# Side-by-side low tokens in the up projections of three feed-forward layers

## The chip, the cores and the metric

The kernel runs on one core of a Trainium2 chip, in one launch. The metric is device microseconds. Of three runs the median before the change is 1688.56 us (1686.68 to 1689.14). TensorE does the matrix products, VectorE and ScalarE the work on elements, GpSimd some of the preparation, SyncE issues the weight loads. The engines run beside each other, each through its own queue in order, and meet at semaphores.

## The reference

Two transformer blocks over 256 tokens of 1024 features, the first with four layers of mixer and feed-forward, the second with one; all in 32-bit floats. The change touches the feed-forward layers:

```python
def rmsnorm(x, g):
    xf = x.astype(jnp.float32)
    y = xf * lax.rsqrt(jnp.mean(xf * xf, axis=-1, keepdims=True) + EPS) * g.astype(jnp.float32)
    return y.astype(x.dtype)
...
def conv_gated_ffn(xn, w_up, conv_w, conv_b, w_down):
    h = causal_depthwise_conv(xn @ w_up, conv_w, conv_b)
    a, g = jnp.split(h, 2, axis=-1)
    return (jax.nn.silu(g) * a) @ w_down
...
        # in the second block
        gate, up = jnp.split(rms_norm(x, g_ffn[i]) @ w_ffn_in[i], 2, axis=-1)
        x = x + (jax.nn.silu(gate) * up) @ w_ffn_out[i]
```

`w_up` is 1024 x 5632 and `w_down` 2816 x 1024; the convolution has three taps along the tokens, per feature.

## The kernel before

**High and low parts.** Every product of 32-bit floats is made of three products in a shorter format. An operand is cut into a high part (a rounding copy) and a low part (the operand less its high part), and high times high, high times low and low times high are added up in PSUM. A weight tile of 128 x 2048 is loaded by SyncE into one of four buffers `raw`; ScalarE makes the high part `whi` (`cut_hi`), VectorE the low part `wlo` (`cut_lo`), three buffers each. The high part of a tile may be written when TensorE has used the tile three before it; the low part waits for the high part, TensorE for the low part, the next load for the low part that frees its buffer. Token parts are `xh` and `xl` for the normalised input, `oh` and `ol` for the gated product.

**A feed-forward layer** (`ffn_pe`, `ffn_act`, `ffn_dve`) goes over 11 blocks of 256 hidden features. Block b has a first up tile (s = 0), a second up tile (s = 1) and the down tile of block b - 2, in this order, so blocks 0 and 1 have no down tile, and the last two down tiles follow block 10. An up tile is 48 products of 256 token columns: 8 depth tiles, 2 feature halves m, 3 products. Both halves m share a PSUM bank of 512 columns; banks 0 to 3 are used in turn by two blocks, so that the up products of a block may start once the values of two blocks before are read. A down tile is 24 products of 512 columns into banks 4 to 7.

**Layers 2, 3 and 4** (the five feed-forward layers are numbered from 0; 4 is that of the second block; `RAW` lists the three) start the up products on tokens not yet scaled by their norm. The row scale is made beside them, and VectorE multiplies it into the values as it reads them out of PSUM (the event `up_scaled`, buffer `up_scaled()` in `arena`). In layers 2 and 3 three taps follow, two instructions each for s = 0 and s = 1: the first tap on ScalarE (`tap2`), the others on VectorE (`tap1`, `up_out`); layer 4 has none. Then ScalarE takes the silu, VectorE multiplies (`gated`), ScalarE makes `oh` and VectorE `ol`, and the down tile may run.

**The order of VectorE's queue** in a settled block is written out in `ffn_dve`: the low part of the down tile, the gated product and its low part for the block before, the low part of the next block's first up tile, the two scalings, eight instructions of taps, the low part of the next second up tile. ScalarE's in `ffn_act`: high part of the down tile, silu, `oh`, high part of the next first up tile, taps, high part of the next second up tile. Small preparation work (hooks) is spread over chosen blocks; `PREP_BANKS` names blocks that wait for one.

Line 107 of the profile is the helper of every product, 113 that of ScalarE, 119 of products and sums of two tensors, 125 of the taps on VectorE.

Of the kernel before, what the change touches and what calls it, by code (L numbers as in the profile page):

```python
# [247 lines left out]
class Net:  # L248
    def __init__(self, nc, A, out, stack):
# [11 lines left out]
        self.xh = sb("xh", [P, KT, T], F32R)  # L261
        self.xl = sb("xl", [P, KT, T], F32R)
# [14 lines left out]
        self.B = [stack.enter_context(nc.psum_tensor(f"ps{i}", [P, 512], F32)) for i in range(8)]  # L277
# [90 lines left out]

    def feat_major_pair(self, pe, w, bank, st):

        for k in range(KT):
            if st in self.RAW and k == 2:
                self.raw_turn_pe(pe, st, 1, 1)
# [193 lines left out]
    def raw_scale_pe(self, pe, st):  # L567
        for t in range(2):
            pe.wait_ge(*self.on("scaled", st, t))
            ins = pe.matmul(self.B[3][:, t * P:(t + 1) * P], self.nones[:, :], self.diag(st)[:, t, :], start=True, stop=True)  # L570
        ins.then_inc(*self.up("r_turned", st))
# [142 lines left out]
    def ffn_pe(self, pe, l, hook=None):  # L714
        st = f"ffn{l}"
        raw = st in self.RAW
        for blk in range(NB + 2):
            if blk < NB:
                for s in range(2):
                    w = self.tile(pe, "up", l, s, blk)  # L720
                    if raw and blk == s == 1:
                        pe.wait_ge(*self.on("r_out", st))
                    if raw and blk >= 2:
                        pe.wait_ge(*self.on("up_scaled", l, blk - 2, s))
# [8 lines left out]
                    if blk == s == 0:  # L733
# [11 lines left out]
            if blk >= 2:  # L745
                b = blk - 2
                w = self.tile(pe, "dn", l, b)
                pe.wait_ge(*self.on("ol_ffn", l, b))
                self.into_residual(pe, w, 2 * (b % 3), ("dn", l, b), st, b == 0, b == NB - 1)

    def ffn_act(self, ac, l, hook=None):
        raw = f"ffn{l}" in self.RAW
        for blk in range(NB + 2):
# [17 lines left out]
            if blk < NB:  # L771
                self.cut_hi(ac, ("up", l, 1, blk))
            if raw and blk == 0:
                ac.wait_ge(*self.on("r_turned", f"ffn{l}"))
                ac.activation(self.raw_scale(), self.B[3][:, 0:256], ACT_F.Copy).then_inc(*self.up("r_out", f"ffn{l}"))
            if hook:
                hook(blk)
            if blk < NB and l < 4:
# [4 lines left out]
                for s in range(2):  # L783
                    ac.wait_ge(*(self.on("up_scaled", l, blk, s) if raw else self.on("tile", "up", l, s, blk)))
# [4 lines left out]
                    ins.then_inc(*self.up("tap2", l, blk, s))  # L789
            if blk >= 2:  # L790
                self.cut_hi(ac, ("dn", l, blk - 2))

    def ffn_dve(self, dv, l, nxt, hook=None):
        st = f"ffn{l}"
        raw = st in self.RAW
        for blk in range(NB + 2):
# [22 lines left out]
            if raw and blk < NB:  # L819
                for s in range(2):  # L820
                    dv.wait_ge(*self.on("tile", "up", l, s, blk))
                    dv.wait_ge(*self.on("r_out", st))
                    if blk:
# [2254 lines left out]
```

## Time and profile before

| | |
|---|---|
| median of three runs | 1688.56 us |
| profiled execution, whole | 1687.84 us |
| its span | 1686.1 us |
| TensorE busy | 1645.1 us (98%) |
| VectorE busy | 1173.7 us (70%) |
| ScalarE busy | 913.3 us (54%) |
| weight loads, 1 MB each, issue to landing | about 5 us |

The span is the time between the profile's first and last instruction. Engines are PE (TensorE), DVE (VectorE), ACT (ScalarE), POOL (GpSimd). Products on TensorE overlap, so their pace is the distance between starts, and not the duration that a row gives. In a view of stretches each row has the stretch, its length, the busy time of PE, PEld (the weight load into TensorE), DVE, ACT and POOL with instructions, then TensorE's granted clock as a share of full speed, the DMA share and GB/s. In brackets at the end of a row in order of time stands how long the engine was idle before it, and what ended that.

### The profile page before, as it was taken

To read this page: it belongs to the slowest core of one execution; us is meant where nothing else is said; L and a number is where in the kernel's file an instruction comes from. 1 tells how busy PE (TensorE), PEld (TensorE's weight loads), DVE (VectorE), ACT (ScalarE), POOL (GpSimd) and SP (SyncE) were. 2 spreads that over 40 slices of the span, in tenths; PEclk is the share of its full clock that TensorE was granted. 3 is DMA by queue.
4 is the path that set the end of the run, shared out by engine and by line. 5 is a ranking of instruction groups with operands and counts; after the bars stand their busy time and mean duration, and the time that the engine had idled before them with its cause. 6 is when DMAs were issued, how large, how long until landed. Compare 5 with 4: busy or idle time off the path is not lost.

```text
span 1686.1 us, 29843 instructions
## 1 busy us (share of the span) xinstructions
PE 1645.1 (98%) x12800; PEld 1515.0 (90%) x12800; DVE 1173.7 (70%) x1639; ACT 913.3 (54%) x1231; POOL 319.5 (19%) x377
## 2 busy tenths in 40 slices
PE   7999999999999998999999999999999999999998
PEld 7988999898999987899998888999988898899998
DVE  5556779757786679578777565788786776665555
ACT  5555544554557777455555555555544755544344
POOL 1211799601380010000000111210007200000000
PEclk9999999999999999999999999999999999999999
DMA  7435556554555553445554533755545622555551
GB/s 250 147 125 172 191 175 229 183 199 131 198 173 200 189 192 122 160 167 195 181 194 134 172 125 114 221 193 195 180 165 162 199 103 92 173 187 184 191 180 46
DMA packets 203396, 286.20 MB, mean 170 GB/s; under 512 B 6432, under 2 KB 162272, under 8 KB 203264
## 3 DMA queue, kind: packets, MB, share of 16 engines
q1 hardware_dynamic: 197584, 272.25, 48.2%
q0 software_dynamic: 2224, 5.75, 1.4%
q10 hardware_dynamic: 3456, 6.29, 1.0%
q8 instruction: 101, 1.65, 0.4%
q14 instruction: 31, 0.25, 0.0%
HBM read 279.03 MB, written 5.24 MB: 169 GB/s over the span
## 4 chain that ended last, share of the span: by engine, by line
PE 89%; DVE 6%; ACT 2%; issue 1%; POOL 1%; DMA 0%; ACTq 0%; SPq 0%; POOLq 0%; DVEq 0%
PE ps L107 88%; DVE wlo L119 2%; PE ps L110 2%; ACT whi L113 1%; ACT arena L113 1%; DVE xres L119 1%; DVE arena L119 1%; POOL sm L119 0%; DVE xl L125 0%; DVE arena L125 0%; DVE ol L119 0%; ACT xh L113 0%; DVE arena L137 0%; DVE arena L128 0%; DVE sm L122 0%
## 5 line engine op out<-in xcount | busy, mean ns | idle before, releaser
L119 DVE TENSOR_TENSOR wlo<-raw,whi 128x2048 fp32r<-128x2048 f32 (+2 forms) x259 | 602.2, 2331 | 212.9 <-ACT whi L113 212.7
L107 PE MATMUL ps<-xh,whi 128*128 128x256 f32 x2296 | 655.3, 285 | 1.7 <-DVE wlo L119 1.2
L107 PE MATMUL ps<-xh,wlo 128*128 128x256 f32 x2296 | 649.4, 283 | 0.0
L107 PE MATMUL ps<-xl,whi 128*128 128x256 f32 x2296 | 649.4, 283 | 0.0
L113 ACT ACTIVATE whi<-raw 128x2048 fp32r<-128x2048 f32 (+2 forms) x259 | 490.9, 1899 | 205.9 <-PE ps L107 202.6
L107 PEld LDWEIGHTS ps<-xh,whi 128*128 128x128 f32 x2296 | 439.3, 191 | 9.3 <-issue 4.0
L107 PEld LDWEIGHTS ps<-xl,whi 128*128 128x128 f32 x2296 | 439.5, 191 | 2.0 <-issue 0.2
L107 PEld LDWEIGHTS ps<-xh,wlo 128*128 128x128 f32 x2296 | 439.4, 191 | 0.1
L107 PE MATMUL ps<-whi,oh 128*128 128x512 f32 (+1 forms) x640 | 247.8, 387 | 0.7 <-ACT arena L113 0.7
L107 PE MATMUL ps<-wlo,oh 128*128 128x512 f32 (+1 forms) x640 | 246.1, 385 | 0.0
L107 PE MATMUL ps<-whi,ol 128*128 128x512 f32 (+1 forms) x640 | 245.6, 384 | 0.0
L119 POOL TENSOR_TENSOR sm<-sm,mhalf 128x1 f32<-128x1 f32 (+1 forms) x24 | 19.8, 829 | 920.5 <-DVE sm L122 919.6
L113 ACT ACTIVATE arena<-ps 128x512 f32<-128x512 f32 (+4 forms) x176 | 77.3, 456 | 147.7 <-PE ps L107 136.3
L107 PEld LDWEIGHTS ps<-whi,oh 128*128 128x128 f32 (+1 forms) x640 | 117.7, 184 | 25.3 <-issue 1.3
L107 PEld LDWEIGHTS ps<-whi,ol 128*128 128x128 f32 (+1 forms) x640 | 117.6, 184 | 24.6
L107 PEld LDWEIGHTS ps<-wlo,oh 128*128 128x128 f32 (+1 forms) x640 | 117.8, 184 | 21.8
L113 ACT ACTIVATE oh<-arena 128x512 fp32r<-128x512 f32 (+2 forms) x68 | 41.6, 612 | 172.9 <-DVE arena L119 172.7
L107 PE MATMUL ps<-arena 128*32 128x63 f32 (+9 forms) x1726 | 94.6, 259 | 13.8 <-issue 4.4
L119 DVE TENSOR_TENSOR arena<-arena 128x512 f32<-128x512 f32 (+5 forms) x156 | 93.7, 618 | 19.6 <-ACT arena L113 17.5
L113 ACT ACTIVATE arena<-arena 128x384 f32<-128x384 f32 (+3 forms) x151 | 86.3, 578 | 36.2 <-DVE arena L125 33.9
L107 PE MATMUL ps<-whi,xh 128*128 128x512 f32 (+1 forms) x272 | 100.2, 368 | 0.9 <-DVE xl L125 0.9
L107 PEld LDWEIGHTS ps<-arena 128*32 128x32 f32 (+3 forms) x1726 | 75.2, 140 | 27.4 <-issue 10.8
(154 smaller groups left out, 1758.8 us busy)
## 6 DMA issues: line engine op xcount, KB each, us to landing
raw<-in_ffn_w_up SPq DMA_DIRECT2D x88, 1024.0 KB, 5.1
raw<-in_ffn_w_down SPq DMA_DIRECT2D x44, 1024.0 KB, 4.8
raw<-in_sb_w_qkv SPq DMA_DIRECT2D x23, 1024.0 KB, 5.3
raw<-in_w_ffn_in SPq DMA_DIRECT2D x22, 1024.0 KB, 5.0
raw<-in_w_in SPq DMA_DIRECT2D x19, 1024.0 KB, 5.0
raw<-in_w_ffn_out SPq DMA_DIRECT2D x11, 1024.0 KB, 4.8
raw<-in_sb_w_o SPq DMA_DIRECT2D x8, 1024.0 KB, 4.9
raw<-in_sg_w_in SPq DMA_DIRECT2D x8, 1024.0 KB, 5.2
```

Source lines behind the costliest of these rows:

```text
L107: return NOP if self.e is None else self.e.matmul(*a, **k)
L110: return NOP if self.e is None else self.e.transpose(*a, **k)
L113: return NOP if self.e is None else self.e.activation(*a, **k)
L119: return NOP if self.e is None else self.e.tensor_tensor(*a, **k)
```

## The change

In layers 2, 3 and 4 high and low tokens lie side by side (`xhl`). For each depth tile and half, the high weights make one product with all 512 columns, and the low weights one of 256 columns onto the left half. High and low sums thus stand side by side in a bank; each half m has a bank of its own, a block uses banks 0 to 3, and the next block's up products wait for the reading of this one's (`up_sum`). ScalarE copies the right half to SBUF (`up_low`), VectorE adds the left half to it (`up_sum`) and then multiplies the row scale in, in place (`up_scaled`). In block 0 both sums are ordered ahead of both scalings. The row scale's bank becomes 4, and two hooks move to block 1 and to bank 7.

```diff
@@ -258,8 +258,8 @@
         self.whi = [sb(f"whi{i}", [P, 2048], F32R) for i in range(NHL)]
         self.wlo = [sb(f"wlo{i}", [P, 2048], F32R) for i in range(NHL)]
         self.x = sb("xres", [P, 2, D])
-        self.xh = sb("xh", [P, KT, T], F32R)
-        self.xl = sb("xl", [P, KT, T], F32R)
+        self.xhl = sb("xhl", [P, KT, 2 * T], F32R)
+        self.xh, self.xl = self.xhl[:, :, 0:T], self.xhl[:, :, T:2 * T]
...
-        self.B = [stack.enter_context(nc.psum_tensor(f"ps{i}", [P, 512], F32)) for i in range(8)]
+        self.ps = stack.enter_context(nc.psum_tensor("ps", [P, 8, 512], F32))
+        self.B = [self.ps[:, i, :] for i in range(8)]
...
+    def feat_wide(self, pe, w, s, st=None):
+
+        for k, m in [(k, m) for k in range(KT) for m in range(2)] if st else [(k, m) for m in range(2) for k in range(KT)]:
+            if st and m == 0:
+                if k == 2:
+                    self.raw_turn_pe(pe, st, 1, 1)
+                pe.wait_ge(*self.on("xl", st, k))
+            bank, c = self.B[2 * s + m], slice(m * P, (m + 1) * P)
+            pe.matmul(bank[:, :], w[0][:, k, c], self.xhl[:, k, :], start=k == 0, stop=False, skip_group_check=True)
+            ins = pe.matmul(bank[:, 0:256], w[1][:, k, c], self.xh[:, k, :], start=False, stop=k == KT - 1, skip_group_check=True)
+        return ins
...
-            ins = pe.matmul(self.B[3][:, t * P:(t + 1) * P], self.nones[:, :], self.diag(st)[:, t, :], start=True, stop=True)
+            ins = pe.matmul(self.B[4][:, t * P:(t + 1) * P], self.nones[:, :], self.diag(st)[:, t, :], start=True, stop=True)
...
-                    if raw and blk == s == 1:
-                        pe.wait_ge(*self.on("r_out", st))
-                    if raw and blk >= 2:
-                        pe.wait_ge(*self.on("up_scaled", l, blk - 2, s))
+                    if raw and blk >= 1:
+                        pe.wait_ge(*self.on("up_sum", l, blk - 1, s))
...
+                    if raw:
+                        ins = self.feat_wide(pe, w, s, st if blk == s == 0 else None)
+                    elif blk == s == 0:
...
+                if raw and b == 0:
+                    pe.wait_ge(*self.on("r_out", st))
+                    if hook:
+                        pe.wait_ge(*self.on("prep_out", l, 1))
                 self.into_residual(pe, w, 2 * (b % 3), ("dn", l, b), st, b == 0, b == NB - 1)
+    def up_low_act(self, ac, l, blk, s):
+
+        ac.wait_ge(*self.on("tile", "up", l, s, blk))
+        if blk:
+            ac.wait_ge(*(self.on("up_out", l, blk - 1, s) if l < 4 else self.on(("silu", "gated")[s], l, blk - 1)))
+        ac.activation(self.up_scaled()[:, 2 * s:2 * s + 2, :], self.ps[:, 2 * s:2 * s + 2, 256:512], ACT_F.Copy).then_inc(*self.up("up_low", l, blk, s))
...
+            if raw and blk < NB:
+                self.up_low_act(ac, l, blk, 0)
             if raw and blk == 0:
+                self.up_low_act(ac, l, 0, 1)
                 ac.wait_ge(*self.on("r_turned", f"ffn{l}"))
-                ac.activation(self.raw_scale(), self.B[3][:, 0:256], ACT_F.Copy).then_inc(*self.up("r_out", f"ffn{l}"))
+                ac.activation(self.raw_scale(), self.B[4][:, 0:256], ACT_F.Copy).then_inc(*self.up("r_out", f"ffn{l}"))
...
                 for s in range(2):
+                    if raw and blk and s:
+                        self.up_low_act(ac, l, blk, 1)
                     ac.wait_ge(*(self.on("up_scaled", l, blk, s) if raw else self.on("tile", "up", l, s, blk)))
                     up = self.up_scaled()[:, 2 * s:2 * s + 2, :] if raw else self.up_bank(blk, s)
                     for m in range(2):
                         ins = ac.activation(c[:, 2 * s + m, :], up[:, m, :], ACT_F.Identity,
                                             scale=self.conv_col(l, blk, 2, s, m), bias=self.conv_col(l, blk, 3, s, m))
                     ins.then_inc(*self.up("tap2", l, blk, s))
+            elif 0 < blk < NB:
+                self.up_low_act(ac, l, blk, 1)
...
             if raw and blk < NB:
-                for s in range(2):
-                    dv.wait_ge(*self.on("tile", "up", l, s, blk))
-                    dv.wait_ge(*self.on("r_out", st))
-                    if blk:
-                        dv.wait_ge(*(self.on("tap2", l, blk - 1, s) if l < 4 else self.on(("silu", "gated")[s], l, blk - 1)))
-                    dv.tensor_tensor(self.up_scaled()[:, 2 * s:2 * s + 2, :], self.up_bank(blk, s),
-                                     self.raw_scale().unsqueeze(1).to_broadcast([P, 2, 256]), ALU.mult).then_inc(*self.up("up_scaled", l, blk, s))
+                for what, s in (("sum", 0), ("sum", 1), ("scale", 0), ("scale", 1)) if blk == 0 else (("sum", 0), ("scale", 0), ("sum", 1), ("scale", 1)):
+                    u, halves = self.up_scaled()[:, 2 * s:2 * s + 2, :], self.ps[:, 2 * s:2 * s + 2, :]
+                    if what == "sum":
+                        dv.wait_ge(*self.on("up_low", l, blk, s))
+                        dv.tensor_tensor(u, halves[:, :, 0:256], u, ALU.add).then_inc(*self.up("up_sum", l, blk, s))
+                    else:
+                        dv.wait_ge(*self.on("up_sum", l, blk, s))
+                        dv.wait_ge(*self.on("r_out", st))
+                        dv.tensor_tensor(u, u, self.raw_scale().unsqueeze(1).to_broadcast([P, 2, 256]),
+                                         ALU.mult).then_inc(*self.up("up_scaled", l, blk, s))
...
         def at(blk):
-            if blk == 4:
-                pe.wait_ge(*self.on("up_out", 3, 3, 0))
+            if blk == 1:
                 pe.wait_ge(*self.on("pe_in1"))
-                b = self.B[2]
...
-            if blk == 4:
+            if blk == 1:
                 dv.wait_ge(*self.on("pe_turned"))
-                dv.tensor_copy(v["PE_T"], self.B[2][:, 0:32].rearrange("p (a b) -> p a b", b=16)).then_inc(*self.up("prep_out", 3, 4))
...
-        ps, b = self.nsa_views()["PS"], self.B[2]
+        ps, b = self.nsa_views()["PS"], self.B[7]
 
         def at(blk):
-            if blk == 2:
-                pe.wait_ge(*self.on("up_scaled", 4, 1, 0))
+            if blk == 1:
                 pe.wait_ge(*self.on("p_in"))
...
-PREP_BANKS = {(0, 2): 1, (3, 5): 4, (4, 3): 2, **{(1, b + 1): b for b in range(1, 5)}}
+PREP_BANKS = {(0, 2): 1, **{(1, b + 1): b for b in range(1, 5)}}
```

On VectorE, in a settled block of layer 2, from the low part of the gated product on, before:

```order
L119 TENSOR_TENSOR ol<-arena,oh 128x512
L119 TENSOR_TENSOR wlo<-raw,whi 128x2048
L119 TENSOR_TENSOR arena<-ps,arena 128x512 x2
L125 SCALAR_TENSOR_TENSOR arena<-arena,cv 128x255 x4
L125 SCALAR_TENSOR_TENSOR arena<-arena,cv 128x254 x4
L119 TENSOR_TENSOR wlo<-raw,whi 128x2048 x2
L119 TENSOR_TENSOR arena<-arena 128x512
```

and with the change (`arena<-ps,arena` is a sum now, `arena<-arena` behind it a scaling, the last row the gated product):

```order
L119 TENSOR_TENSOR ol<-arena,oh 128x512
L119 TENSOR_TENSOR wlo<-raw,whi 128x2048
L119 TENSOR_TENSOR arena<-ps,arena 128x512
L119 TENSOR_TENSOR arena<-arena 128x512
L119 TENSOR_TENSOR arena<-ps,arena 128x512
L119 TENSOR_TENSOR arena<-arena 128x512
L125 SCALAR_TENSOR_TENSOR arena<-arena,cv 128x255 x4
L125 SCALAR_TENSOR_TENSOR arena<-arena,cv 128x254 x4
L119 TENSOR_TENSOR wlo<-raw,whi 128x2048 x2
L119 TENSOR_TENSOR arena<-arena 128x512
```

Two scalings became sum, scaling, sum, scaling, in the same place of the queue, ahead of the taps.

On ScalarE, from the making of `oh` to the next silu of the same layer, before:

```order
L113 ACTIVATE oh<-arena 128x512
L113 ACTIVATE whi<-raw 128x2048
L113 ACTIVATE arena<-arena,cv 128x256 x4
L113 ACTIVATE whi<-raw 128x2048 x2
L113 ACTIVATE arena<-arena 128x512
```

and with the change:

```order
L113 ACTIVATE oh<-arena 128x512
L113 ACTIVATE whi<-raw 128x2048
L113 ACTIVATE arena<-ps 128x512
L113 ACTIVATE arena<-arena,cv 128x256 x2
L113 ACTIVATE arena<-ps 128x512
L113 ACTIVATE arena<-arena,cv 128x256 x2
L113 ACTIVATE whi<-raw 128x2048 x2
L113 ACTIVATE arena<-arena 128x512
```

The low tokens' copy of the first half stands before ScalarE's four taps, that of the second half between its taps of the first half and those of the second.

## Rows read from the trace of the kernel before

**Rows 1.** The page's first part: busy us, share of the span, instructions.
```profile
PE 1645.1 (98%) x12800; PEld 1515.0 (90%) x12800; DVE 1173.7 (70%) x1639; ACT 913.3 (54%) x1231; POOL 319.5 (19%) x377
```

**Rows 2.** TensorE in order of time, layer 2: start us, duration us, engine, line, instruction.
```profile
837.31 0.28 PE L107 MATMUL ps<-xh,whi 128*128 128x256 f32 x1
...
848.83 0.40 PE L107 MATMUL ps<-whi,oh 128*128 128x512 f32 x1
...
854.29 0.28 PE L107 MATMUL ps<-xh,whi 128*128 128x256 f32 x1
```

**Rows 3.** VectorE in order of time, one block of layer 3.
```profile
1081.25 2.29 DVE L119 TENSOR_TENSOR wlo<-raw,whi 128x2048 fp32r<-128x2048 f32 x1 [1.11 <-ACT whi L113]
1083.46 1.28 DVE L119 TENSOR_TENSOR arena<-ps,arena 128x512 f32<-128x512 f32 x2
1085.30 3.44 DVE L125 SCALAR_TENSOR_TENSOR arena<-arena,cv 128x255 f32<-128x255 f32 x8 [0.56 <-ACT arena L113]
1088.66 4.49 DVE L119 TENSOR_TENSOR wlo<-raw,whi 128x2048 fp32r<-128x2048 f32 x2
...
1094.45 0.69 DVE L119 TENSOR_TENSOR ol<-arena,oh 128x512 fp32r<-128x512 f32 x1 [0.70 <-ACT oh L113]
1096.25 2.29 DVE L119 TENSOR_TENSOR wlo<-raw,whi 128x2048 fp32r<-128x2048 f32 x1 [1.11 <-ACT whi L113]
```

**Rows 4.** ScalarE in order of time, the same block.
```profile
1084.17 2.08 ACT L113 ACTIVATE arena<-arena,cv 128x256 f32<-128x256 f32 x4 [2.96 <-DVE arena L119]
1086.16 3.70 ACT L113 ACTIVATE whi<-raw 128x2048 fp32r<-128x2048 f32 x2
```

**Rows 5.** Busy us by stretch: a block of layer 2, one of layer 4.
```profile
838.59:855.57 16.98, 16.98 (x122) 16.02 (x121) 12.61 (x15) 8.98 (x10) 0.00 (x0) 1.00 0.57 186
...
1523.21:1540.19 16.98, 16.98 (x122) 16.02 (x121) 9.46 (x8) 6.90 (x5) 0.00 (x0) 1.00 0.55 186
```

**Rows 6.** Groups by form, whole span: busy us, mean ns of one, idle before.
```profile
L119 DVE TENSOR_TENSOR arena<-ps,arena 128x512 f32<-128x512 f32 x98 | 65.6, 685 | 28.3 <-PE ps L107 20.6 <-ACT arena L113 7.1
L119 DVE TENSOR_TENSOR arena<-arena 128x512 f32<-128x512 f32 x67 | 55.6, 831 | 0.1
...
L113 ACT ACTIVATE arena<-ps 128x512 f32<-128x512 f32 x60 | 34.6, 600 | 88.0 <-PE ps L107 80.5 <-PE ps L110 7.4
...
L113 ACT ACTIVATE arena<-ps 128x256 f32<-128x256 f32 x30 | 9.8, 375 | 30.2 <-PE ps L107 27.9 <-PE ps L110 2.4
```

**Rows 7.** VectorE in order of time: the scalings of blocks 0, 1, 2, layer 2.
```profile
741.58 1.29 DVE L119 TENSOR_TENSOR arena<-ps,arena 128x512 f32<-128x512 f32 x2 [1.16 <-ACT arena L113]
...
754.40 1.28 DVE L119 TENSOR_TENSOR arena<-ps,arena 128x512 f32<-128x512 f32 x2
...
767.20 1.28 DVE L119 TENSOR_TENSOR arena<-ps,arena 128x512 f32<-128x512 f32 x2
```

**Rows 8.** TensorE in order of time: the last down tile starts, layers 2 and 3.
```profile
910.67 0.39 PE L107 MATMUL ps<-whi,oh 128*128 128x512 f32 x1
...
1227.40 0.39 PE L107 MATMUL ps<-whi,oh 128*128 128x512 f32 x1
```

**Rows 9.** VectorE in order of time, layer 3: blocks 0, 5 and 7.
```profile
1057.85 1.29 DVE L119 TENSOR_TENSOR arena<-ps,arena 128x512 f32<-128x512 f32 x2 [1.16 <-ACT arena L113]
...
1133.65 5.37 DVE L125 SCALAR_TENSOR_TENSOR arena<-arena,cv 128x255 f32<-128x255 f32 x6 [0.36 <-ACT arena L113]
...
1166.36 0.16 DVE L137 CAST sm<-sm 128x3 f32<-128x3 int32 x1
...
1168.26 3.24 DVE L125 SCALAR_TENSOR_TENSOR arena<-arena,cv 128x255 f32<-128x255 f32 x8
```

**Rows 10.** GpSimd in order of time beside block 5 of layer 3.
```profile
1136.08 2.84 POOL L122 TENSOR_SCALAR arena<-arena 128x1024 f32<-128x1024 f32 x1
```

**Rows 11.** Busy us in two stretches of the third mixer, columns as in rows 5.
```profile
655.00:669.00 14.00, 8.47 (x416) 7.58 (x417) 13.77 (x22) 8.55 (x21) 0.00 (x0) 1.00 0.49 171
669.00:674.00 5.00, 5.00 (x188) 4.75 (x185) 5.00 (x8) 3.51 (x10) 0.00 (x0) 0.66 0.17 59
```

More of the change, by code:

```diff
@@ L367, in feat_major @@
         return ins
+    def feat_wide(self, pe, w, s, st=None):
[8 more added lines that the diff above has]
+        return ins
     def feat_major_pair(self, pe, w, bank, st):
         for k in range(KT):
-            if st in self.RAW and k == 2:
-                self.raw_turn_pe(pe, st, 1, 1)
             pe.wait_ge(*self.on("xl", st, k))
@@ L732, in ffn_pe @@
                         self.raw_turn_pe(pe, st, 0, 1)
-                    if blk == s == 0:
+                    if raw:
+                        ins = self.feat_wide(pe, w, s, st if blk == s == 0 else None)
+                    elif blk == s == 0:
                         ins = self.feat_major_pair(pe, w, self.B[0], st)
@@ L2045, in at @@
         def at(blk):
-            if blk == 4:
-                pe.wait_ge(*self.on("up_out", 3, 3, 0))
+            if blk == 1:
                 pe.wait_ge(*self.on("pe_in1"))
-                b = self.B[2]
+                b = self.B[7]
                 pe.transpose(b[:, 0:16], v["PST"][0:16, 0, :], self.ident[0:16, 0:16])
@@ L2069, in at @@
         def at(blk):
-            if blk == 4:
+            if blk == 1:
                 dv.wait_ge(*self.on("pe_turned"))
-                dv.tensor_copy(v["PE_T"], self.B[2][:, 0:32].rearrange("p (a b) -> p a b", b=16)).then_inc(*self.up("prep_out", 3, 4))
+                dv.tensor_copy(v["PE_T"], self.B[7][:, 0:32].rearrange("p (a b) -> p a b", b=16)).then_inc(*self.up("prep_out", 3, 1))
             if blk == 5:
@@ L2864, in at @@
         def at(blk):
-            if blk == 2:
+            if blk == 1:
                 ac.wait_ge(*self.on("p_turned"))
-                ac.activation(self.oh[:, 6:8, :], self.B[2][:, :].rearrange("p (a b) -> p a b", b=256), ACT_F.Copy).then_inc(*self.up("oh", "p"))
+                ac.activation(self.oh[:, 6:8, :], self.B[7][:, :].rearrange("p (a b) -> p a b", b=256), ACT_F.Copy).then_inc(*self.up("oh", "p"))
         return at
@@ L2871, in at @@
         def at(blk):
-            if blk == 2:
+            if blk == 1:
                 dv.wait_ge(*self.on("oh", "p"))
-                dv.tensor_tensor(self.ol[:, 6:8, :], self.B[2][:, :].rearrange("p (a b) -> p a b", b=256), self.oh[:, 6:8, :].bitcast(F32),
-                                 ALU.subtract).then_inc(*self.up("prep_out", 4, 2))
+                dv.tensor_tensor(self.ol[:, 6:8, :], self.B[7][:, :].rearrange("p (a b) -> p a b", b=256), self.oh[:, 6:8, :].bitcast(F32),
+                                 ALU.subtract).then_inc(*self.up("prep_out", 4, 1))
         return at
```

## Prediction

> **What bounds the kernel now.** I read the first part of the page, then the order of time on TensorE, VectorE and ScalarE through one feed-forward block, then the groups by form. The page has TensorE busy for 98% of the span [rows 1], so at first sight only TensorE's pace counts. In a settled block of layer 2 its products run without a gap: the first up product starts at 837.31, the first down product at 848.83, the next block's first up product at 854.29 [rows 2]. That is 96 up products of 256 columns in 11.52 us, 0.1200 us each, 24 down products of 512 columns in 5.46 us, 0.2275 us each, and 16.98 us for a block.
>
> The number that decides stands on VectorE. Where it runs behind TensorE it goes as fast as its own chain lets it: in layer 3, low part to low part, 1081.25 to 1096.25, is 15.00 us for a block [rows 3]. So VectorE's queue has 1.98 us of slack in a block, although it is busy for only 12.61 of 16.98 us [rows 5]: the rest is waits for ScalarE inside the chain. The reader should see in rows 3 that after the two scalings at 1083.46 the taps start only at 1085.30, because ScalarE's own taps, four in a row from 1084.17 [rows 4], come between.
>
> **TensorE's part.** For each of 8 depth tiles and 2 halves, three 256-column products become one of 512 and one of 256: 0.2275 + 0.1200 = 0.3475 us for 0.3600, if the mixed pair keeps these paces; no row shows the mix. 0.0125 us times 32 is 0.40 us a block, so 16.58 us, and 4.4 us in each of three layers of 11 blocks. At best the change is therefore worth 13.2 us. The paces say that a product costs its columns at the 2.4 GHz level (256 more columns cost 0.1075 us) and about 0.013 us besides. The Trainium skill, "TensorE: Matmul & The Clock Gate", section "Wait — 56ns, not 53.3ns?", gives that extra as only about 2.5 ns. By it a merged pair saves 2.5 ns, an estimated 0.9 us a layer in place of 4.4; the trace has the larger value, and the sum goes by the trace.
>
> **VectorE's and ScalarE's part.** Let c be what the change adds to VectorE's chain in one block of the layers with taps. The nearest durations: a product of PSUM with SBUF 685 ns, ScalarE's 512-column read of PSUM 600 ns [rows 6]. In rows 3 and 4 a dependent instruction starts 0.71 us after the start of the 0.68 us product it waits for (1083.46 to 1084.17), two such products take 1.28 us, so an independent one follows after 0.61. ScalarE's two taps of a half let VectorE go on 1.13 us after their start (1084.17 to 1085.30); four occupy it for 1.99, so the next instruction after two can start 1.0 after them. From the start of the first sum:
> the first scaling at 0.71, since it needs the sum; ScalarE's taps of the first half at 1.42; ScalarE's copy of the second half's low tokens at 2.42, since it is queued behind those taps; its 0.60 done and seen at 3.05, where VectorE's second sum starts; the second scaling at 3.76; VectorE's taps at 4.37. Before, they came 1.84 after the first scaling: 2.53 more. ScalarE's taps of the second half start at 4.47 and free VectorE's at 5.60; the first half's two taps (eight take 3.36, 0.42 each) fill only 4.37 to 5.21, so 0.39 is lost again. c = 2.92. The loop becomes 17.92 us, over TensorE's 16.58: VectorE sets the pace.
>
> Queued behind the second sum's new wait are the scaling, the eight taps, the low parts of the next two weight tiles and the gate product; TensorE waits for those low parts. ScalarE's low copies of the first half hide in VectorE's 1.11 us wait and low part before the first sum. The new wait of TensorE for the sum of the block before (one set of up banks in place of two) falls beside the same chain; once it is late, the later limit is the low part of the second up tile. VectorE does not wait for TensorE in turn: by the same walk the second up tile is done some 5 us before its sum is reached. Weight loads keep their order; they follow the low parts, and none is added. One layout for both token parts and one for all banks move no instruction, and TensorE's wait for the row scale, put off from the second up tile to the first down tile, is met long before: nothing for these.
>
> **The ledger of a layer, along VectorE.** Layer 2: the scalings of block 0 start at 741.58, those of block 1 12.82 later, of block 2 12.80 later [rows 7]. In block 0 the change orders both sums ahead of both scalings, in time that VectorE waits anyway; I take 0.3 for ScalarE's copy ahead of the row scale, and no c. Then 12.82 to block 1's first sum, 12.80 + c to block 2's, 8 times 17.92 to block 10's, and from there to the end of the last low part of the gated product: 1083.46 to 1094.45 and 0.69 more, less one weight tile's low part of 2.20 (the last block has one in place of two), 9.48 + c [rows 3]. Sum: 741.88 + 12.82 + 15.72 + 143.36 + 12.40 = 926.2. The last down tile needs it and starts at 910.67 today [rows 8]: 15.5 us later.
> Layer 3: from 1057.85 [rows 9] the same 0.3 + 184.3 gives 1242.5 for a last down tile that starts at 1227.40 [rows 8], 15.1 later. Two stalls that slack hides today come on top: GpSimd's work at 1136.08 [rows 10], during which six taps take 5.37 us in place of 2.5 at 0.42 each, and the position products from 1166.36 to 1168.26 [rows 9]. I take 2.0 and 1.5 of their 2.9 and 1.9, as each lies partly in waits: 18.6 in all.
> Layer 4: no taps, VectorE busy for 9.46 of 16.98 us [rows 5], 2.6 us of sums and dependences more still fits under 16.58; TensorE's gain stays, -4.4. The two hooks that move to block 1 add one short copy and one 0.68 us product there; both lie in blocks that are already late or have room, so nothing.
> 15.5 + 18.6 - 4.4 = +29.7.
> The profiled execution took 1687.84 us, its span of 1686.1 and 1.7 around it; 1687.84 + 29.7 = 1717.5. It lies 0.7 below the median of the runs, so I say 1718.
>
> **Bounds.** c counts 20 times. ScalarE's read of 256 columns took 375 ns and an SBUF product averages 831 ns over the whole kernel [rows 6]. With 0.375 for the copy (0.23 less) and three dependent steps of 0.64 in place of 0.71, c is about 2.5; with 0.83 in place of 0.68 for all four products about 3.5. I take 2.92, as the forms of this very stage show it. That is -9 and +12 us, so 1709 to 1730 for this case by itself; GpSimd's share moves it by 2 more.
>
> **Rivals.**
> *The chain stays hidden (faster).* VectorE's busy time rises by four products' net 1.3 us to about 14 of 16.58, so by busy shares nothing is late. Then the 13.2 us come through: 1674.6. It decides if c is below 1.58, that is, if ScalarE's second copy did not stand behind the taps or the waits were free. Against it: the two sums and their dependences alone are 1.4, and the copy's queue the rest. 8%.
> *The chain about breaks even.* c near 2: layers 2 and 3 unchanged but for a few us, layer 4 gains 4.4: 1685 to 1692. Only with dependences much shorter than the 0.71 us shown. 4%.
> *The clock falls as well.* TensorE would idle 1.4 us in each late block. In the trace the clock was granted at 0.66 over 669 to 674, the lower level for part of it, after 14 us in which TensorE was busy for 8.47 [rows 11]; that cost 1.7 us. One such stretch a block outlasts the 1.4 idle by 0.3: with 18 late blocks some 5 us, 1723. TensorE would stay busy for 92% of a block, unlike before 669. In its section "A second HAM failure mode: psum-queue depth-cycling" the same page of the Trainium skill has a kernel whose short pauses between groups of products moved the clock back and forth. The trace bears it out only after far longer idling. 5%.
> *The wide product is no cheaper.* If the 512-column product paces at 0.24 or more beside the 256-column one, layer 4 gains nothing and the others, bound elsewhere, don't notice: 1722. 3%.
>
> **How the numbers follow.** The forecast has 80%, the rivals 8, 4, 5 and 3. Faster or slower by over 0.2%, 3.4 us, is what a measurement here can tell from no change. Faster 0.08, same 0.04, slower 0.88. The range is 1704 to 1731: the bounds of c, with 5 us more below, since the start and tail terms can shrink; the two slower rivals lie in it, the faster one and the even one are left out.
>
> **What the profile would show.** In layers 2 and 3: blocks 17.9 us apart; idle time of TensorE before the second up tile, released by VectorE's low part; VectorE's second sum idle for about 1.7 us, released by ScalarE; the last down tile late by 3 us or more. In layer 4: blocks of 16.6 us without gaps. The forecast is wrong if the loop stays under 16.6 there, if ScalarE's second copy starts before the taps of the first half end, or if TensorE's wide pairs take other than 0.347 us.

## The result and the profile after

The changed kernel takes 1721.69 us (median of 4 runs, 1721.28 to 1724.22) where the kernel before takes 1688.73 beside it: a ratio of 1.0196, 95% interval 1.0182 to 1.0211. The forecast was 1718 in a range of 1704 to 1731. The profiled execution took 1721.72, its span 1720.0.

The page's first part, where [rows 1] stood, and its chain of what ended last by engine, first of the change, then of the kernel before:

```profile
PE 1647.6 (96%) x11744; PEld 1460.8 (85%) x11744; DVE 1218.1 (71%) x1705; ACT 943.8 (55%) x1297; POOL 320.7 (19%) x377
...
PE 67%; DVE 21%; ACT 8%; issue 3%; POOL 1%; DMA 0%; ACTq 0%; SPq 0%; POOLq 0%; DVEq 0%
```
```profile
PE 89%; DVE 6%; ACT 2%; issue 1%; POOL 1%; DMA 0%; ACTq 0%; SPq 0%; POOLq 0%; DVEq 0%
```

TensorE's busy time hardly differs, and VectorE is busy for 71% only. But VectorE and ScalarE now hold 29% of the chain, where they held 8%. So look at VectorE through one block of layer 2, low part to low part, as in [rows 3]:

```profile
768.65 2.29 DVE L119 TENSOR_TENSOR wlo<-raw,whi 128x2048 fp32r<-128x2048 f32 x1 [1.11 <-ACT whi L113]
770.86 0.68 DVE L119 TENSOR_TENSOR arena<-ps,arena 128x512 f32<-128x512 f32 x1
771.58 0.69 DVE L119 TENSOR_TENSOR arena<-arena 128x512 f32<-128x512 f32 x1
773.91 0.69 DVE L119 TENSOR_TENSOR arena<-ps,arena 128x512 f32<-128x512 f32 x1 [1.64 <-ACT arena L113]
774.63 0.69 DVE L119 TENSOR_TENSOR arena<-arena 128x512 f32<-128x512 f32 x1
775.24 0.87 DVE L125 SCALAR_TENSOR_TENSOR arena<-arena,cv 128x255 f32<-128x255 f32 x2
776.49 2.46 DVE L125 SCALAR_TENSOR_TENSOR arena<-arena,cv 128x255 f32<-128x255 f32 x6 [0.37 <-ACT arena L113]
778.86 4.49 DVE L119 TENSOR_TENSOR wlo<-raw,whi 128x2048 fp32r<-128x2048 f32 x2
783.27 0.69 DVE L119 TENSOR_TENSOR arena<-arena 128x512 f32<-128x512 f32 x1
784.65 0.69 DVE L119 TENSOR_TENSOR ol<-arena,oh 128x512 fp32r<-128x512 f32 x1 [0.70 <-ACT oh L113]
786.46 2.29 DVE L119 TENSOR_TENSOR wlo<-raw,whi 128x2048 fp32r<-128x2048 f32 x1 [1.11 <-ACT whi L113]
```

The loop is 786.46 - 768.65 = 17.81 us. The second sum waits 1.64 us for ScalarE. Why is seen on ScalarE in the same block, as in [rows 4]:

```profile
772.30 1.09 ACT L113 ACTIVATE arena<-arena,cv 128x256 f32<-128x256 f32 x2 [3.21 <-DVE arena L119]
773.30 0.57 ACT L113 ACTIVATE arena<-ps 128x512 f32<-128x512 f32 x1
775.36 1.09 ACT L113 ACTIVATE arena<-arena,cv 128x256 f32<-128x256 f32 x2 [1.49 <-DVE arena L119]
```

The copy of the second half's low tokens (773.30) runs only after the first half's taps (772.30), which wait for VectorE's first scaling. What TensorE waits for: total us, times, longest, in layer 2 (700 to 960), then in layer 3 (1040 to 1270):

```profile
PE ps L107 <- DVE wlo L119: 7.1, 8, 2.5
PE ps L107 <- DVE arena L119: 3.1, 2, 2.8
PE ps L107 <- DVE ol L119: 3.1, 1, 3.1
...
PE ps L107 <- DVE wlo L119: 9.8, 8, 3.7
PE ps L107 <- DVE ol L119: 3.1, 1, 3.1
PE ps L107 <- DVE arena L119: 3.0, 2, 2.8
```

Low weight parts that come late, the sums of the block before (`arena`), and once a layer the low part of the gated product ahead of the last down tile (`ol`): waits that the settled block of [rows 2] did not have; in the kernel before, TensorE waits 0.2 us in all for low parts from 700 to 890. The last down tile of layer 2 on TensorE, [rows 8] before:

```profile
925.75 0.77 PE L107 MATMUL ps<-whi,oh 128*128 128x512 f32 x1 [3.08 <-DVE ol L119]
926.31 0.63 PE L107 MATMUL ps<-wlo,oh 128*128 128x512 f32 x1
...
928.87 0.47 PE L107 MATMUL ps<-wlo,oh 128*128 128x512 f32 x1
```

It starts 15.1 us later than before, and its second to eighth products start 0.43 us apart in place of 0.2275: TensorE's clock is at its lower level there, 1.2 GHz (the granted clock stands under the last experiment).

To say where the time went, I take the last product of the same weight tile in both traces and note how much later it is. The columns of layers 2 and 3 end with the first weight tile behind the layer, that of the second mixer with the first tile of layer 4. All figures are us against the trace of before. The runs in the lower rows are those of the next section.

| kernel | before layer 2 | layer 2 | layer 3 | second mixer | layer 4 | whole |
|---|---|---|---|---|---|---|
| the change | +0.8 | +15.9 | +20.0 | -1.3 | -1.6 | +33.8 |
| four extra on VectorE | +5.3 | +15.6 | +18.8 | 0.0 | 0.0 | +39.7 |
| two extra | +1.8 | +2.9 | +4.4 | -1.5 | 0.0 | +7.6 |
| layer 4 only | +5.8 | 0.0 | 0.0 | -1.6 | -1.6 | +2.6 |
| early copy | +4.5 | +2.6 | +3.3 | -1.3 | -1.6 | +7.5 |
| early copy, grouped | +0.6 | -0.3 | +2.7 | -1.2 | -3.2 | -1.5 |
| reads in waits, grouped | +4.6 | -3.3 | -2.9 | -1.6 | -3.1 | -6.3 |
| reads in waits, alternating | +0.8 | -1.6 | -1.6 | -1.6 | -1.7 | -5.6 |
| the change, grouped | +1.9 | +15.8 | +19.9 | -1.3 | -3.2 | +33.2 |
| the change, wait filled | +1.7 | +14.9 | +19.3 | -1.3 | -1.4 | +33.2 |

(The columns leave out a few hundredths between layers.) Two columns are not the change's doing. Before layer 2 the programs are alike, and executions of one kernel differ there by several us, as the clock falls in the mixers in one and not in another; 29 runs of the kernel before beside one set of experiments spread from 1686.29 to 1693.35, and the twelve of the early copy lie in two groups, six up to 1690.13 and six from 1694.34, with their median between. And the -1.3 of the second mixer is a stretch at the lower level (clock 0.62 over 1419.50 to 1424.00) that the trace of before has and most others don't. A single profiled time is therefore read by its layers, and a median only with its interval.

### The profile page after: what moved, and what is told of

It reads as the page before. It is cut to its first block, busy times and chain, and to the rows that moved or that the text cites. A ratio compares the mean times of both kernels' runs of the same rounds, so it can differ in the third digit from the quotient of the medians.

```text
span 1720.0 us, 27823 instructions
## 1 busy us (share of the span) xinstructions
PE 1647.6 (96%) x11744; PEld 1460.8 (85%) x11744; DVE 1218.1 (71%) x1705; ACT 943.8 (55%) x1297; POOL 320.7 (19%) x377
## 4 chain that ended last, share of the span: by engine, by line
PE 67%; DVE 21%; ACT 8%; issue 3%; POOL 1%; DMA 0%; ACTq 0%; SPq 0%; POOLq 0%; DVEq 0%
PE ps L107 65%; DVE wlo L119 10%; DVE arena L119 5%; DVE arena L125 4%; ACT arena L113 4%; ACT whi L113 3%; PE ps L110 2%; POOL sm L119 1%; DVE xres L119 1%; DVE xhl L125 0%; DVE ol L119 0%; DVE sm L122 0%; DVE arena L137 0%; ACT xhl L113 0%; DVE arena L128 0%
## 5 line engine op out<-in xcount | busy, mean ns | idle before, releaser
L107 PE MATMUL ps<-xhl,whi 128*128 128x256 f32 (+2 forms) x3536 | 834.7, 320 | 24.9 <-DVE wlo L119 17.8
L107 PEld LDWEIGHTS ps<-xhl,whi 128*128 128x128 f32 (+1 forms) x3536 | 586.9, 191 | 86.4 <-DVE wlo L119 29.5
L107 PE MATMUL ps<-xhl,wlo 128*128 128x256 f32 x2296 | 648.9, 283 | 0.0
L107 PEld LDWEIGHTS ps<-xhl,wlo 128*128 128x128 f32 x2296 | 438.4, 191 | 1.1
L113 ACT ACTIVATE arena<-ps 128x512 f32<-128x512 f32 (+3 forms) x242 | 115.4, 491 | 173.1 <-PE ps L107 161.4
L107 PE MATMUL ps<-whi,xhl 128*128 128x512 f32 (+1 forms) x544 | 154.7, 366 | 1.0 <-DVE xhl L125 0.9
L119 DVE TENSOR_TENSOR arena<-arena 128x512 f32<-128x512 f32 (+4 forms) x222 | 139.2, 640 | 21.7 <-ACT arena L113 17.5
L107 PEld LDWEIGHTS ps<-whi,xhl 128*128 128x128 f32 x544 | 98.1, 189 | 18.0 <-DVE wlo L119 1.1
L119 DVE TENSOR_TENSOR arena<-ps,arena 128x512 f32<-128x512 f32 (+2 forms) x122 | 74.7, 627 | 47.6 <-ACT arena L113 44.5
L113 ACT ACTIVATE arena<-arena,cv 128x256 f32<-128x256 f32 x88 | 47.9, 594 | 95.5 <-DVE arena L119 95.5
```

The costliest lines, as they stand in the source:

```text
L107: return NOP if self.e is None else self.e.matmul(*a, **k)
L113: return NOP if self.e is None else self.e.activation(*a, **k)
L119: return NOP if self.e is None else self.e.tensor_tensor(*a, **k)
```

## The experiments

**VectorE's loop made as much longer, without the change.** In the kernel before, each scaled half is repeated twice in place, its maximum with itself; four more instructions a block in layers 2 and 3, each waiting for the one ahead of it.

```diff
                     dv.tensor_tensor(self.up_scaled()[:, 2 * s:2 * s + 2, :], self.up_bank(blk, s),
                                      self.raw_scale()...
+                    for j in range(2 if l < 4 else 0):
+                        u = self.up_scaled()[:, 2 * s:2 * s + 2, :]
...
+                        dv.tensor_tensor(u, u, u, ALU.max)...
```

> The kernel before with its old products and its two sets of banks; in layers 2 and 3 VectorE repeats each of the two scaled halves twice in place (the maximum of the value with itself, the same value), four instructions of 128x512 more a block, each waiting for the one ahead of it. Theory (VectorE's chain has 1.98 us of slack in a block, whatever TensorE's products cost): four dependent instructions of some 0.70 add 2.8 to the loop of 15.0, 0.8 over TensorE's 16.98, so blocks 17.8 apart, layer ends 15 to 18 us late each, and a time of 1712 to 1722, about that of the change. Rival (the banks or the wide products make the loss, VectorE is only 75% busy and takes four short instructions for nothing): within 3 us of the kernel before.

Measured: 1721.77 (1720.65 to 1727.54), ratio 1.0206, interval 1.0190 to 1.0222: the time of the change, with the old products and banks. VectorE in one block of layer 2:

```profile
845.38 2.29 DVE L119 TENSOR_TENSOR wlo<-raw,whi 128x2048 fp32r<-128x2048 f32 x1 [1.11 <-ACT whi L113]
847.59 0.69 DVE L119 TENSOR_TENSOR arena<-ps,arena 128x512 f32<-128x512 f32 x1
848.31 1.42 DVE L119 TENSOR_TENSOR arena<-arena 128x512 f32<-128x512 f32 x2
849.65 0.68 DVE L119 TENSOR_TENSOR arena<-ps,arena 128x512 f32<-128x512 f32 x1
850.36 1.42 DVE L119 TENSOR_TENSOR arena<-arena 128x512 f32<-128x512 f32 x2
...
862.90 2.29 DVE L119 TENSOR_TENSOR wlo<-raw,whi 128x2048 fp32r<-128x2048 f32 x1 [1.11 <-ACT whi L113]
```

The loop is 17.52 us, over TensorE's 16.98. So VectorE's chain alone makes a loss of this size. That the sums agree so closely is partly chance: up to block 3 this run loses 8.6 us in layer 2 and the change 6.7, and its later blocks lose less. Half the dose:

> As the run with four repeated instructions on VectorE, with half the dose: each scaled half repeated once, two dependent instructions more a block in layers 2 and 3 of the kernel before. Theory (slack of 1.98 us a block): 1.4 us more leave the loop at 16.4 under TensorE's 16.98; in settled blocks nothing, only the layers' starts and ends (where VectorE is last) give 1 to 3 us each, so 2 to 6 us over the kernel before. Rival (no threshold, each instruction on VectorE costs in proportion): half of the +33.7 of the full dose, about +17.

Measured: 1696.2, ratio 1.0048 (1.0035 to 1.0061), 8 us where 2 to 6 were expected. By layers +2.9 and +4.4, nearly all of it in one step at block 3, behind a wait of TensorE of 2.4 us for VectorE's low part; from there to the layer's end the delay stays the same to 0.02 us. So there is a threshold, and settled blocks take 1.4 us for nothing. But at a layer's start, where blocks have no down tile and VectorE's 12.8 us [rows 7] stand against 11.52 of products, the load shows. In layer 3 the clock falls behind that wait as well (0.62 over 1099.00 to 1103.50), which makes that step the larger one.

**The change in layer 4 alone.** Layers 2 and 3 keep the old products, banks and waits, and layer 3 its hook in block 4; the new layouts of tokens and banks stay.

```diff
+    WIDE = ("ffn4",)
-                    if raw:
+                    if wide:
                         ins = self.feat_wide(...)
```

> The change in layer 4 alone; layers 2 and 3 are those of the kernel before. Theory (all of the loss is made in the layers with taps, layer 4 gains 1.7): 1.7 us below the kernel before, so about 1687, with no half-rate stretch of the clock in layers 2 and 3. Rival (the layout of tokens and banks, the moved hooks or code loading cost something by themselves, since the changed kernel is 0.8 us late already before layer 2): at or above the kernel before.

Measured: 1688.12, ratio 0.9997 (0.9985 to 1.0009): too little to tell by time. By layers 0.0, 0.0 and -1.6: the layouts cost nothing, and layer 4, with its hook and banks as in the change, gains 1.6. Layer 3's moved hook is not in this run.

**The copy ahead of the taps.** One edit to the change, on ScalarE:

```diff
                 self.up_low_act(ac, l, blk, 0)
+                self.up_low_act(ac, l, blk, 1)
...
-                    if raw and blk and s:
-                        self.up_low_act(ac, l, blk, 1)
```

> One edit to the changed kernel: ScalarE's copy of the second half's low tokens stands right behind that of the first half, ahead of all four taps; VectorE's order stays. Theory (in layers 2 and 3 VectorE's chain sets the pace, and of the 2.8 us added to its loop about 1.4 are the two sums, the rest waits made by the copy's place behind the taps): the loop falls from 17.8 to about 16.4 us, under TensorE's 16.8, so the blocks of layers 2 and 3 run 16.8 apart without TensorE waiting, the half-rate stretches there go too, and the time is 1682 to 1688. Rival A (the half-rate stretches of TensorE's clock in these layers cost the time, and idle time only goes with them): still above 1710. Rival B (one set of up banks, TensorE waiting for the sums, is what costs): the sums come no later than before, but TensorE's wait for them stays, 1700 or more.

Measured: 1692.24 (1688.54 to 1698.22), ratio 1.0022 (1.0008 to 1.0036). 29 of the 33 us are gone by moving one copy in a queue, so rival A falls. But 1682 to 1688 was too hopeful: layers 2 and 3 still lose 2.6 and 3.3. VectorE in a settled block of layer 2:

```profile
853.11 2.29 DVE L119 TENSOR_TENSOR wlo<-raw,whi 128x2048 fp32r<-128x2048 f32 x1 [1.11 <-ACT whi L113]
855.32 0.68 DVE L119 TENSOR_TENSOR arena<-ps,arena 128x512 f32<-128x512 f32 x1
856.03 0.69 DVE L119 TENSOR_TENSOR arena<-arena 128x512 f32<-128x512 f32 x1
857.35 0.69 DVE L119 TENSOR_TENSOR arena<-ps,arena 128x512 f32<-128x512 f32 x1 [0.62 <-ACT arena L113]
...
869.90 2.29 DVE L119 TENSOR_TENSOR wlo<-raw,whi 128x2048 fp32r<-128x2048 f32 x1 [1.11 <-ACT whi L113]
```

ScalarE's copy, for which the second sum waits 0.62 us:

```profile
856.72 0.60 ACT L113 ACTIVATE arena<-ps 128x512 f32<-128x512 f32 x1 [3.17 <-PE ps L107]
```

16.79 us a block, and the 0.62 is now ScalarE waiting for TensorE: there TensorE sets the pace. What is left lies mostly at the layer's start, on TensorE as block 2 begins:

```profile
759.81 0.77 PE L107 MATMUL ps<-xhl,whi 128*128 128x512 f32 x1 [2.80 <-DVE arena L119]
```

That is rival B in small: the only bank set is not read yet, since blocks 0 and 1 have no down tile and VectorE is behind them. Right behind this wait the clock falls (0.53 over 759.40 to 763.00, in layer 3 0.55 over 1080.20 to 1084.00), so the half-rate stretches expected to go did not all go, and of the 4.3 us that TensorE falls back at this place in layer 2 some 1.5 are the clock's. Settled blocks then win part of it back.

**The products grouped**, on top of the early copy: in each half eight of 512 columns, then eight of 256.

```diff
             pe.matmul(bank[:, :], w[0][:, k, c], self.xhl[:, k, :], ...)
-            ins = pe.matmul(bank[:, 0:256], w[1][:, k, c], self.xh[:, k, :], ...)
...
+            elif k == KT - 1:
+                for j in range(KT):
+                    ins = pe.matmul(bank[:, 0:256], w[1][:, j, c], self.xh[:, j, :], ...)
```

> As the run with the early copy, and within one half of an up tile the eight 512-column products of the high weights go first, then the eight 256-column products of the low weights, where the changed kernel alternates them. Theory (a 512-column product that alternates with a 256-column one takes 0.236 to 0.240 us, one behind another of 512 only 0.2275 as in the down tile): a pair falls from 0.353 to 0.3475, a block of layer 4 from 16.79 to 16.6, and the time is 4 to 6 us below the early copy alone. Rival (the pair costs 0.353 in any order): the same time within 1 us, blocks of 16.8.

Measured: 1689.12, ratio 1.0007 (0.9997 to 1.0017), 3 us under the early copy where 4 to 6 were expected, and the two intervals overlap. By layers the gain in layer 4 goes from -1.6 to -3.2; in layer 2 some 1.5 of the step from +2.6 to -0.3 is the clock, which did not fall there in this run (1.00 over 755.00 to 765.00) behind the same wait of 2.8 us. The products themselves show the gain. TensorE in layer 4, first in the change, then in the kernel of the next experiment, whose rows take eight products together (start of the first, time to the end of the last):

```profile
1560.17 0.40 PE L107 MATMUL ps<-xhl,whi 128*128 128x512 f32 x1
1560.41 0.28 PE L107 MATMUL ps<-xhl,wlo 128*128 128x256 f32 x1
1560.52 0.40 PE L107 MATMUL ps<-xhl,whi 128*128 128x512 f32 x1
...
1561.23 0.40 PE L107 MATMUL ps<-xhl,whi 128*128 128x512 f32 x1
```

and the grouped one:

```profile
1548.18 1.98 PE L107 MATMUL ps<-xhl,whi 128*128 128x512 f32 x8
1549.99 1.11 PE L107 MATMUL ps<-xhl,wlo 128*128 128x256 f32 x8
1550.94 2.00 PE L107 MATMUL ps<-xhl,whi 128*128 128x512 f32 x8
...
1559.32 0.40 PE L107 MATMUL ps<-whi,oh 128*128 128x512 f32 x1
```

Alternating, three pairs take 1.06 us, 0.353 each, of which the wide product 0.24 (1560.17 to 1560.41). Grouped, the 32 pairs of a block take 1559.32 - 1548.18 = 11.14, 0.348 a pair; the first eight, at 1550.94 - 1548.18 = 2.76, are the fastest.

**The reads inside waits.** With grouped products and the second half's copy ahead of the taps, in layers 2 and 3: ScalarE's copy of the first half between silu and `oh`, VectorE's sum of it between the gated product and `ol`, its scaling behind `ol`.

```diff
                 ac.activation(self.gate_buf(b), gin, ACT_F.Silu)...
+                if raw and l < 4 and blk < NB:
+                    self.up_low_act(ac, l, blk, 0)
...
                 dv.tensor_tensor(p, ain, self.gate_buf(b), ALU.mult)...
+                if raw and l < 4 and blk < NB:
+                    self.up_read(dv, "sum", l, blk, 0)
                 dv.wait_ge(*self.on("oh_ffn", l, b))
                 dv.tensor_tensor(self.ol[...], p, self.oh[...], ALU.subtract)...
+                if raw and l < 4 and blk < NB:
+                    self.up_read(dv, "scale", l, blk, 0)
```

> The grouped products with the early copy, and in layers 2 and 3 the first half is read inside waits that VectorE has anyway: ScalarE's copy of its low tokens between silu and oh, VectorE's sum between the gated product and its low part (a wait of 0.70 us today), the scaling behind that low part (a wait of 1.11). Only sum and scaling of the second half then lengthen VectorE's chain. Theory (VectorE's chain and the late sums of block 1, for which block 2's products wait with one set of banks, are all that keeps the wide product's gain in layers 2 and 3 from showing): the chain is back at about 15 us, no wait of TensorE for sums at the layers' starts and no late last down tile, blocks of 16.6 in all three layers, 10 to 13 us under the kernel before: 1675 to 1678. Rival (what is left at the layers' starts and ends is due to something else, the order of products or the clock): 1685 or more.

Measured: 1678.79 (1676.94 to 1682.86), ratio 0.9948 (0.9935 to 0.9961): 9 us faster than the kernel before, the fastest here; 10 to 13 was expected. All three layers now gain about 3. VectorE in a block of layer 2:

```profile
846.51 0.69 DVE L119 TENSOR_TENSOR arena<-ps,arena 128x512 f32<-128x512 f32 x1 [0.99 <-ACT arena L113]
847.12 0.68 DVE L119 TENSOR_TENSOR ol<-arena,oh 128x512 fp32r<-128x512 f32 x1
847.72 0.68 DVE L119 TENSOR_TENSOR arena<-arena 128x512 f32<-128x512 f32 x1
848.83 2.29 DVE L119 TENSOR_TENSOR wlo<-raw,whi 128x2048 fp32r<-128x2048 f32 x1 [0.43 <-ACT whi L113]
852.10 0.69 DVE L119 TENSOR_TENSOR arena<-ps,arena 128x512 f32<-128x512 f32 x1 [0.97 <-ACT arena L113]
...
865.45 2.29 DVE L119 TENSOR_TENSOR wlo<-raw,whi 128x2048 fp32r<-128x2048 f32 x1 [0.43 <-ACT whi L113]
```

ScalarE's copy for the first of its sums:

```profile
845.88 0.60 ACT L113 ACTIVATE arena<-ps 128x512 f32<-128x512 f32 x1 [3.06 <-PE ps L107]
```

The loop is 16.62 us and has room: both sums wait about 1 us for a copy that itself waits for TensorE's products, 3.06 us here and 2.67 for the second. The wait for `oh` is gone, and of the one for `whi` 0.43 is left. TensorE's waits of 2.8 at block 2 and of 3.1 at the last down tile are gone too: in layer 2 no wait of its is over 0.7 us. So the rival falls, and the lost gain lay in VectorE's queue.

The same kernel with the products alternating as in the change:

> The kernel with the reads inside VectorE's waits, but 512- and 256-column products alternating as in the change. Theory (TensorE now sets the pace in all three layers, and the alternating pair costs 0.353 us, the grouped one 0.3475): blocks 16.8 in place of 16.6, 0.18 times some 30 blocks, so 5 us over that kernel, about 1684, still 4 under the kernel before. Rival (the order of products matters only in layer 4, since VectorE still sets the pace elsewhere): 2 us over it, 1681.

Measured: 1682.93 (1682.10 to 1684.18), ratio 0.9961 (0.9948 to 0.9974). The median is 4 us over the grouped one, but each set beside its own runs of the kernel before, 6.7 us are gained in place of 9.2, and the intervals overlap: time alone does not decide between the 5 expected and the rival's 2. The layers do. They gain 1.6, 1.6 and 1.7 in place of 3.3, 2.9 and 3.1, so the order of the products is worth some 1.5 us in each layer where TensorE sets the pace, layers 2 and 3 included. And where it doesn't, in the change with the products grouped and all reads as in the change:

> The changed kernel with one edit: within a half, the eight 512-column products go ahead of the eight 256-column ones; all reads stay where the change has them. Theory (in layers 2 and 3 VectorE's chain of 17.8 us sets the pace, so cheaper products there only lengthen TensorE's waits): nothing in layers 2 and 3, 1.5 to 2 us in layer 4, so about 1720, blocks 17.8 apart in layer 2. Rival (TensorE's price of the wide pair makes part of the loss in these layers): 5 us or more under the changed kernel, 1716 or less.

Measured: 1720.8 (1718.73 to 1721.14), ratio 1.0181 (1.0163 to 1.0199). Layers 2 and 3 stay at +15.8 and +19.9, layer 4 goes to -3.2: cheaper products are worth nothing under VectorE's chain.

**The wait filled.** The change, with twelve products that nobody reads ahead of the last down tile in layers 2 and 3:

```diff
+                if raw and l < 4 and b == NB - 2:
...
+                    for j in range(12):
+                        pe.matmul(self.B[0][:, :], self.xhl[:, j % KT, 0:P], self.xhl[:, (j + 1) % KT, :], ...)
```

> The changed kernel, with twelve products of 512 columns into a bank that is free by then, whose results nobody reads, ahead of the last down tile of layers 2 and 3, where TensorE waits 3.1 us for VectorE. Theory (the clock falls to the lower level in that tile because TensorE has idled right before it): the half-rate stretches at about 925 and 1263 us go, each gives back about 1.7, time about 3 us under the changed kernel, 1717 to 1720. Rival (the clock falls from the idling of the blocks before, whatever stands in the last wait): the stretches stay, and the time is that of the changed kernel or up to 2 us over it.

Measured: 1721.36, ratio 1.0201 (1.0186 to 1.0215): by time no difference. In the trace the clock stays up. Stretches of the last down tile (columns as in [rows 5], TensorE's granted clock third from the end), first of the change, then with the wait filled:

```profile
925.70:929.10 3.40, 3.35 (x8) 2.71 (x9) 2.39 (x2) 3.38 (x3) 0.00 (x0) 0.51 0.70 272
```
```profile
926.70:930.10 3.40, 3.36 (x15) 2.84 (x16) 2.40 (x2) 3.38 (x3) 0.00 (x0) 1.00 0.69 263
```

At 1.00 fifteen products start where eight did at 0.51. Up to the end of this tile layers 2 and 3 get 1.4 and 1.7 us shorter, about the 1.7 expected of each. But in the mixer behind, TensorE then waits longer for VectorE (1.3 us in place of 0.8, and 3.0 in place of 2.1), and 1.0 and 0.7 are left. So idling right before the tile is what brings the clock down there, and it costs the change 1.7 us in all.

## Why the prediction was right

**The bound and the mechanism** were right: VectorE's chain with ScalarE inside it took over from TensorE, although VectorE is busy for only 78% of such a block (13.92 of 17.81 us, row below). A loop made as much longer on VectorE alone makes the same loss; taking the copy's wait out of the queue undoes 29 of 33 us.

**The walk within c**, from the first sum, forecast against rows of the change: first scaling 0.71 and 0.72, ScalarE's taps 1.42 and 1.44, the second copy 2.42 and 2.44, the second sum 3.05 and 3.05, the second scaling 3.76 and 3.77, VectorE's taps 4.37 and 4.38. Only the last wait was smaller: from the start of the taps to the next low part 3.62 where 3.36 + 0.39 = 3.75 was taken. c = 17.81 - 15.00 = 2.81 for 2.92. Durations of the same form in the same stage, [rows 3, 4], were worth more than the bounds of 2.5 and 3.5 around them.

**The ledger.** It forecast how late each last down tile starts. In layer 2 that is 925.75 - 910.67 = 15.1 us, less the 0.8 from before the layer 14.3, where 15.5 was forecast: ten blocks with c smaller by 0.11 make 1.1 of the difference. In layer 3 it is 1262.47 - 1227.40 = 35.1, less the 16.7 from before the layer 18.4, where 18.6 was forecast. So close a hit is luck: c was smaller there too, and GpSimd's share was taken too small by 0.9. The clock, which the forecast had at nothing, then adds 1.6 and 1.7 us within these two tiles, and so the table has +15.9 and +20.0. VectorE in layer 3, and GpSimd beside it:

```profile
1162.30 5.37 DVE L125 SCALAR_TENSOR_TENSOR arena<-arena,cv 128x255 f32<-128x255 f32 x6 [0.37 <-ACT arena L113]
```
```profile
1162.71 1.91 POOL L119 TENSOR_TENSOR arena<-arena 128x1024 f32<-128x1024 f32 x1
1164.72 2.84 POOL L122 TENSOR_SCALAR arena<-arena 128x1024 f32<-128x1024 f32 x1
```

Six taps take 5.37 us here and 2.46 in layer 2. On a chain without slack all of the 2.9 counts, not the 2.0 taken: the loop around it, 1154.45 to 1175.17, is 20.72 us in place of 17.81. No run takes GpSimd's work away, so that it is the cause is read from the rows alone.

**The step that was mis-sized** is TensorE's gain, -4.4 in layer 4: it was -1.6. "0.2275 + 0.1200 = 0.3475 us, if the mixed pair keeps these paces" was the condition, and alternating products do not keep them: 0.353, which is the last of the prediction's own signs of being wrong. Of the 0.0125 us saved by a pair 0.007 is left, and a block of 16.98 becomes 16.79, not 16.58. The rival that the wide product paces at 0.24 came half true. Grouped, the pair is at 0.348, as forecast, a block is at 16.6, and the layer gains 3.1 to 3.2; most of the rest to 4.4 is lost in the layer's first three blocks. The Trainium skill, "TensorE: Matmul & The Clock Gate", section "Wait — 56ns, not 53.3ns?", gives some 2.5 ns a product besides its columns, by which a layer would have gained an estimated 0.9 us. The traces, 1.6 alternating and 3.2 grouped, lie between that and the forecast, nearer to the forecast once the products are grouped.

**Called nothing.** The single set of banks costs nothing in the change, as said, since the low parts come later still; that is read from the rows, no run of the change has two sets. With the chain mended a wait of TensorE at the layer's start stands behind it, 2.8 us in layer 2 and 2.6 in layer 3, and with the clock's fall behind that wait layers 2 and 3 lose 2.6 and 3.3. The layouts cost nothing, as layers 2 and 3 of the run with layer 4 alone show. The hooks and the row scale's wait stand in no run apart; layer 4 gains 1.6 with them there, and layer 3 gains 2.9 with its hook in the run with the reads inside waits.

**The clock** did fall, against the 5% given: at five places in layers 2 and 3, from about 782, 926, 1089, 1171 and 1263 us. The forecast had TensorE busy for 92% of a late block; in the block shown above it was busy for 15.34 of 17.81 us, 86%, at a mean clock of 0.90, and its one wait of 2.47 us stood ahead of the product at 781.21:

```profile
768.65:786.46 17.81, 15.34 (x73) 12.89 (x72) 13.92 (x18) 9.71 (x12) 0.00 (x0) 0.90 0.49 165
```

The price was 1.7 us and not 5: three of the five lie beside VectorE's chain, where TensorE waits anyway. The loop shown above has one of them in it and is as long as the next.

**The sum.** +29.7 forecast, +33.8 in the traces: layer 4 makes 2.8 of the difference, layer 3 1.4, layer 2 0.4, and chance before layer 2 (+0.8) and in the second mixer (-1.3) the rest.

## What to carry to other kernels

Find each engine's own loop, with its waits, before crediting another engine with a gain: here TensorE was busy for 98%, and 2 us of slack in VectorE's chain decided. Work that must be added to such a chain is put where the chain waits already, and a helper's copy ahead of what waits for the chain: the same products, sums and copies cost 33 us in one order of reads and let 7 be gained in another, 9 with the products grouped as well. One bank set in place of two shows its price only when the next bound is gone, so look at the layer's first blocks as well as the settled ones.

## What was not expected of the hardware

Products of 512 and 256 columns, alternating with a new weight tile each, take 0.353 us a pair in settled blocks, grouped by eight 0.348; why is open. In the first full block of layer 2 of the early copy the alternating pair, too, took 0.347 (746.44 to 747.83 for four).

TensorE's clock fell to its lower level in a block in which it idled some 2.5 us before one tile, and after two waits of 3.1 us; a filled wait kept it up. Not every such wait brought it down: after one of 2.8 us at block 2 of layer 2 it fell in the early copy and stayed at 1.00 with the products grouped, and in the run with four extra instructions it stayed at 1.00 after a wait of 2.7 us ahead of layer 3's last down tile (1260 to 1275).

The time before layer 2 differed by up to 5.8 us between executions of programs that are alike there, which is as much as some of the effects sought: only a comparison by layers showed them.
